# Attention passes of a head pair in the order dilation 4, 1, 16, and the last pass by tiles 0, 2, 4, 6, 1, 3, 5, 7

## What was changed

A pair takes its dilations in the order 4, 1, 16. The pass of dilation 16 goes through its classes by tile in the order `TORD`, and the normalisation follows that order. The first sum of a pair (class 0 of dilation 4: phases 0, 4, 8, 12, which lie in tiles 0, 2, 4, 6) waits for four normalised tiles, and the first sum of class 2 for all eight. The first q and k weights loaded are those of dilation 4, and the next stage waits for a tile by its place in `TORD`.

```diff
-                e.dma_start(out=wqk0[:, 0], in_=w_q_d[0]).then_inc(d_wq[0], 16)
-                e.dma_start(out=wqk0[:, 1], in_=w_k_d[0]).then_inc(d_wk[0], 16)
+                e.dma_start(out=wqk0[:, 0], in_=w_q_d[4]).then_inc(d_wq[0], 16)
+                e.dma_start(out=wqk0[:, 1], in_=w_k_d[4]).then_inc(d_wk[0], 16)
...
-            seq = [(p, g) for p in range(4) for g in (0, 1, 2)]
+            seq = [(p, g) for p in range(4) for g in (1, 0, 2)]
+            TORD = (0, 2, 4, 6, 1, 3, 5, 7)
...
             def unit(num):
                 n, j = num // NU, num % NU
-                per = GROUPS[seq[n][1]][1] // 256
+                g = seq[n][1]
+                per = GROUPS[g][1] // 256
+                if g == 2:
+                    return n, 2 * TORD[j // 2] + j % 2, 0
                 return n, j // per, j % per
...
             def tile_no(n, c, u):
-                return tiles_before[n] + c * tiles_a_class[seq[n][1]] + u
+                g = seq[n][1]
+                if g == 2:
+                    return tiles_before[n] + 2 * TORD.index(c // 2) + c % 2
+                return tiles_before[n] + c * tiles_a_class[g] + u
...
-                        for tt in range(8):
-                            tsl = slice(tt * 512, (tt + 1) * 512)
-                            e.wait_ge(a_rq, 8 * p + tt + 1)
+                        for q in range(8):
+                            tsl = slice(TORD[q] * 512, (TORD[q] + 1) * 512)
+                            e.wait_ge(a_rq, 8 * p + q + 1)
...
-                def norm_piece(p, tt):
-                    tsl = slice(tt * 512, (tt + 1) * 512)
-                    m = 8 * p + tt
-                    e.wait_ge(v_os, evicted_by(NU * (3 * p + 2) + 2 * tt + 1))
+                def norm_piece(p, q):
+                    tsl = slice(TORD[q] * 512, (TORD[q] + 1) * 512)
+                    m = 8 * p + q
+                    e.wait_ge(v_os, evicted_by(NU * (3 * p + 2) + 2 * q + 1))
...
-                    if num % NU == 0 and n >= 1:
-                        if n % 3 == 0:
+                    if num % NU == 0 and n % 3:
+                        e.wait_ge(v_os, tiles_before[n])
+                    if n >= 1 and n % 3 == 0 and u == 0:
+
+                        if c == 0:
+                            e.wait_ge(p_at, 16 * p - 8)
+                        elif c == 2:
                             e.wait_ge(p_at, 16 * p)
-                        else:
-                            e.wait_ge(v_os, tiles_before[n])
...
-                        e.wait_ge(p_at, 48 + 2 * (tt + 1))
+                        e.wait_ge(p_at, 48 + 2 * (TORD.index(tt) + 1))
```

More of the change, by code:

```diff
@@ L937, in build @@
             for p in range(4):
-                for tt in range(8):
-                    norm_after.setdefault(8 * (3 * p + 2) + tt + 2, []).append((p, tt))
+                for q in range(8):
+                    norm_after.setdefault(8 * (3 * p + 2) + q + 2, []).append((p, q))
             def s3_pool(e):
```

## The computation

```python
ATTN_GROUPS = ((128, 1), (512, 4), (2048, 16))      # window, dilation; SEQ = 4096
for g, (window, dilation) in enumerate(ATTN_GROUPS):
    hs = slice(g * 8, (g + 1) * 8)
    o, lse = dilated_window_attention(q[:, :, hs], k[:, :, hs], v[:, :, hs], window, dilation, slopes[hs])
    outs.append(o); lses.append(lse)
mix_w = softmax(stack(lses), axis=0)
attn = sum(mix_w[..., None] * stack(outs), axis=0)  # 8 slots x 64 wide
attn_out = attn.reshape(B, S, 512) @ w_attn_out
# query t attends to t + j*dilation, |j*dilation| <= window/2, inside its residue class mod dilation
```

## The kernel as it stood

| | us |
|---|---|
| median of 3 runs | 2489.72 (2489.57 to 2490.81) |
| profiled execution, its own time | 2491.82 |
| its span, slowest core (2) | 2490.3 |
| spans of the eight cores | 2483.1 to 2490.3 |
| granted clock of the cores, mean | 0.984 to 0.986 |
| TensorE matmul busy, core 2 | 2370.3 (95%) |
| VectorE, ScalarE, GpSimd busy | 1422.4, 1082.5, 742.0 |
| attention passes on core 2 | about 766 to 1250 |

### One profiled run, no edit

One profiled execution on the slowest core, in us unless ns is written; L12 is line 12 of the kernel. 1 busy time (PEld: TensorE's weight loads), 2 busy tenths in 40 slices (PEclk: granted clock), 3 DMA queues, 4 the chain that ended last, 5 costly groups with the idle time before them and its releaser, 6 DMA issues.

```text
span 2490.3 us, 39672 instructions; the slowest of 8 cores (2483.1 to 2490.3 us)
## 1 busy us (share of the span) xinstructions
PE 2370.3 (95%) x12369; PEld 1143.3 (46%) x12614; DVE 1422.4 (57%) x2180; ACT 1082.5 (43%) x1711; POOL 742.0 (30%) x783
## 2 busy tenths in 40 slices
PE   5999999899999989898899998999999999999998
PEld 3544555444445545454444444444444444444443
DVE  4543665644425766666734445788778887732222
ACT  2213444555534555556632222555555555511111
POOL 4432555233320121212243332344343443300000
PEclk9999999999999999999899999999999999999999
DMA  8644773522122222221456544123322122355552
GB/s 196 197 111 105 143 151 108 145 68 68 54 52 45 40 51 44 46 49 43 87 153 179 157 137 135 35 74 87 78 69 60 53 73 55 86 185 162 191 188 101
DMA packets 181226, 252.84 MB, mean 102 GB/s; under 512 B 57184, under 2 KB 137952, under 8 KB 176928
## 3 DMA queue, kind: packets, MB, share of 16 engines
q1 hardware_dynamic: 161680, 208.09, 27.4%
q0 software_dynamic: 19344, 42.21, 10.8%
HBM read 196.79 MB, written 95.42 MB: 117 GB/s over the span
## 4 chain that ended last, share of the span: by engine, by line
PE 60%; issue 3%; ACT 3%; DVE 2%; POOL 1%; ACTq 0%; DVEq 0%; POOLq 0%
PE ps L37 55%; PE ps L1067 3%; PE ps L1050 1%; ACT cv L1609 1%; DVE cv L1617 1%; POOL at L979 1%; DVE ca L1617 1%; POOL ab L1533 1%; PE ps L127 1%; ACT ca L1597 0%; ACT rl L1126 0%; PE ps L1045 0%; ACT pT L1144 0%; ACT rq L1131 0%; DVE t_uT L132 0%
## 5 line engine op out<-in xcount | busy, mean ns | idle before, releaser
L37 PE MATMUL ps<-t_uT,wuv 128*128 128x512 bf16 x1380 | 330.6, 379 | 5.0 <-issue 0.8
L37 PE MATMUL ps<-t_uT,wua 128*128 128x512 bf16 x1380 | 331.0, 380 | 2.2 <-DVE hT L1417 0.7
L1533 POOL TENSOR_TENSOR ab<-sa,cv 128x512 bf16<-128x512 f32 x154 | 195.8, 1272 | 371.2 <-DVE cv L1617 305.2
L37 PE MATMUL ps<-wd,actt 128*128 128x512 bf16 x1254 | 286.5, 380 | 4.8 <-DVE ca L1617 3.3
L1617 DVE SCALAR_TENSOR_TENSOR cv<-ps,t_vecs,cv 128x512 f32<-128x512 f32 (+1 forms) x352 | 218.4, 662 | 125.7 <-ACT cv L1609 125.7
L37 PEld LDWEIGHTS ps<-t_uT,wuv 128*128 128x128 bf16 x1408 | 134.3, 98 | 181.8 <-issue 31.7
L1617 DVE SCALAR_TENSOR_TENSOR ca<-ps,t_vecs,ca 128x512 f32<-128x512 f32 (+1 forms) x352 | 217.2, 659 | 0.3 <-ACT ca L1597 0.3
L37 PEld LDWEIGHTS ps<-t_uT,wua 128*128 128x128 bf16 x1408 | 137.8, 98 | 166.9 <-issue 1.6
L1572 ACT ACTIVATE sa<-ca 128x512 f32<-128x512 f32 x154 | 97.1, 630 | 267.7 <-DVE ca L1617 128.0
L37 PEld LDWEIGHTS ps<-wd,actt 128*128 128x128 bf16 x1280 | 125.6, 98 | 155.7 <-issue 6.0
L1222 DVE TENSOR_TENSOR pT<-pT,E 128x1024 bf16<-128x1024 bf16 (+1 forms) x192 | 137.0, 713 | 87.8 <-ACT pT L1144 87.8
(11 more groups left out here) (160 smaller groups left out, 3681.1 us busy)
## 6 DMA issues: line engine op xcount, KB each, us to landing
act_scr<-ab SPq DMA_DIRECT2D x20, 1024.0 KB, 3.9
t_xt<-x SPq DMA_DIRECT2D x32, 512.0 KB, 6.5
xt<-x SPq DMA_DIRECT2D x32, 512.0 KB, 4.6
h_scr<-hT SPq DMA_DIRECT2D x32, 512.0 KB, 5.3
ht<-h_scr SPq DMA_DIRECT2D x32, 512.0 KB, 3.8
out<-ot SPq DMA_DIRECT2D x32, 512.0 KB, 2.6
v_scr<-t_vt SPq DMA_DIRECT2D x96, 128.0 KB
vb<-v_scr SPq DMA_DIRECT2D x12, 1024.0 KB, 6.9
```

The lines of the kernel that those rows point to most:

```text
L37: ins = e.matmul(out, lhsT=l, rhs=m, start=(i == 0), stop=(i == n - 1))
L1533: e.tensor_tensor(out=ab[b][:, tt * 512:(tt + 1) * 512], in0=sa[k % NSA][:], in1=buf(n, cv, c0v)[:], op=ALU.mult).then_inc(p_ab, 1)
```

## A guess before measuring

The prediction took TensorE to set the pace in the attention stage. Three pair starts at -25.6 us, plus 3 x 0.5 to 1 us back, were summed to about -23.5 to -24.5, giving 2465.5 us, range 2461.5 to 2471.

## On the chip

New time over old: 0.9909, so faster.

| | before | after |
|---|---|---|
| median, us | 2489.72 | 2467.8 |
| ratio (95% interval) | | 0.9909 (0.9894 to 0.9925) |
| span of the profiled execution, slowest core | 2490.3 | 2466.3 |
| spans of the eight cores | 2483.1 to 2490.3 | 2459.8 to 2466.3 |
| granted clock of the cores, mean | 0.984 to 0.986 | 0.989 to 0.990 |

A forecast was written before the change was run, and what follows sets the result against it.

The forecast's parts named there:

- The size of one start: Start of a head pair in attention: 6.0 us of idle TensorE plus 2.5 us of low clock, 8.5 us, saved three times.
- The idle part: Three pair starts in attention: TensorE's wait, through VectorE, for GpSimd's eight normalised tiles should vanish, 18.1 us in all.
- The clock part: Behind each pair start's wait: the granted clock falls to 0.50, costing 2.5 us of full-speed work; it should stay up.
- What came back: At each of three pair starts: ScalarE's last two normalisations beside exponentials, and dilation 1 needing all of q; 1 us estimated.
- The sum: Whole kernel: -25.6 us plus 3 x 0.5 to 1 us, written as about -23.5 to -24.5 us, giving 2465.5 us.
- The half not needed: First sum of a pair: dilation 4's first two classes need only four normalised tiles, the fourth begun some 15 us early.
- The strongest rival: Dilation 4 to 1 step in every pair: an equally long wait and clock fall, four costing 34 us, about 2498 us; slower 0.03.

## Review

### Why the prediction was right

**What set the time.** The kernel became 22 us faster (ratio 0.9909, 0.9894 to 0.9925) because at each of the three starts of a new head pair the first sum, which overwrites the sums of the pair before, no longer waits until GpSimd has normalised the eighth tile of that pair. With that one wait put back, and the new orders of passes and tiles kept, the kernel took 0.9993 of the time before (0.9982 to 1.0004), and TensorE idled 6.05 us at the first start, to the hundredth as before the change. The wait is the cause; the orders only make it possible to shorten it, since in the old order the first sum of a pair wrote into all eight tiles.

**The size of one start.** The prediction put it at 6.0 us of idle TensorE and 2.5 us for the low clock behind it, 8.5 us. The idle part went from 18.1 to 2.4 us on three starts, 15.7 us less. The clock part was measured by itself: with the wait kept but TensorE fed 24 unread matmuls in it, the clock read 1.00 where it had read 0.50 (2.4 against 1.2 GHz), eight matmuls behind the wait took 1.90 us where they had taken 3.60, and the stretch that holds the three starts shrank from 398.7 to 391.6 us on core 2, 7.1 us, 2.4 for each start. So more than a quarter of what each start cost was not in the wait but behind it. Together the two parts make 22.8 of the 23.2 us that this core lost in the stretch. A shorter wait of 1.52 us at the same place, in the run that took the tiles in plain order, left the clock at 1.00. The Trainium skill, "TensorE: Matmul & The Clock Gate", section "Part 1: The HAM clock gate (the "warmup" mystery)", calls the throttled state the default, released by activity; the case agrees: the same wait and the same DMA burst left the clock at 1.00, not 0.50, once TensorE had work.

**What came back.** The prediction put 1 us at each start, and 0.5 to 1 in its sum, for ScalarE, which carries the last normalisations beside the exponentials of the new pass. The trace shows 0.8 us each, 2.4 us in all. ScalarE's exponential comes late behind the logarithm and exponential of a tile, VectorE's multiply waits for it, and the first copy stands behind that multiply. When the last two normalisations were moved two steps later, the wait at the start vanished and one of 0.70 us appeared where they had gone, with the total at 2.3 us. The Trainium skill, "TensorE: Matmul & The Clock Gate", section "Architectural detail: the array is 16× 32×32, not 1× 128×128", says that ScalarE and VectorE are strict FIFO; the traces agree: scores that TensorE had ready at 884.06 us were taken up at 885.88, right behind the logarithm and exponential of the tile placed ahead of them.

**The sum.** The sum itself has a slip. Its terms, 25.6 us gone and three times 0.5 to 1 us back, give 22.6 to 24.1 us less; the prediction wrote 23.5 to 24.5 and named 2465.5 us, 24.2 less. Measured were 21.9 us less between the medians (18.7 to 26.4 by the interval of the ratio) and 2467.8 us, within the range of 2461.5 to 2471. In the stretch with the three starts, 22.1 to 23.2 us went, depending on the core. On core 2 the terms came out as 25.6 less 2.4, that is 23.2. The slip explains about 1 of the 2.3 us by which the named time was too low; the rest, 1.3 us, lies within the interval.

**The half not needed.** The prediction had the first sum need only four normalised tiles, the last of them ready 15 us early. With the plain tile order, where the first sum needs seven of the eight tiles, the kernel still took 0.9923 of the time before. The seventh tile came only 0.6 us after the copy wanted it, and the clock did not fall. The order of the passes with its later wait for the eighth tile did nearly all; the order of the tiles is worth 2.2 to 2.8 us in the stretch with the three starts.

**The way to the other side.** The strongest rival was that the step from the dilation 4 to the dilation 1 pass, now in every pair, opens a wait as long as the one removed. It came to 0.6 us in each of the four pairs (2.4 us in all, for ScalarE's last q tile), against 2.2 us in three places before at the start of a pair: it moved with the dilation 1 pass, and each was no longer than before. The next stage, which asks for tile 1 ahead of its turn in the new order, waited 0.2 us for GpSimd, as before the change.

### What to carry to other kernels

Where a buffer is overwritten while its last tiles are still being read, ask which tiles the first writes touch, and put first the pass whose first part touches few of them; being one tile less strict brought nearly all here, because the seventh tile came only 0.6 us after it was wanted and the eighth some 5 us. Price a wait of the engine that sets the pace with the stretch behind it: look at the granted clock and at the length of equal instructions before and after. A wait caused by an engine's order of work can move with the work: moved by two steps, the normalisations made the same wait there. Whether another place would have taken them without one was not tried.

### What the runs showed of the hardware

- An idle stretch of 6.05 us of TensorE left the granted clock at 0.50 (1.2 GHz) for about 5 us of work: eight matmuls of 512 columns took 3.60 us instead of 1.90. Idle stretches of 0.81 and 1.52 us at the same place left it at 1.00.
- Unread matmuls in the place of a wait gained time by themselves: 24 of them at each of three waits made the old kernel faster by the ratio 0.9983 (0.9972 to 0.9993) and its stretch with the three waits 7.1 us shorter on core 2, though they added 72 matmuls of work.
- On the chip of the experiments cores 4 to 7 had a mean granted clock of 0.977 with the kernel before, cores 0 to 3 0.985, in executions otherwise alike; the kernel took 2495.95 us there and 2489.72 on the other chip. Whole times were compared only within one chip.
